# Attention in pairs of heads and one normalisation of the gates for all PEER heads, in a transformer block on one core

## Chip, core and metric

The kernel runs on one core of a Trainium2 chip. Its engines are TensorE (PE, with its weight loads as PEld), VectorE (DVE), ScalarE (ACT), GpSimd (POOL) and the DMA queues that SyncE (SP), ACT and POOL issue to. Each engine works through its own list of instructions in order and waits on semaphores for the others. The metric is the device time of one execution in microseconds.

## What is computed

One block on 512 tokens of width 1024, all in float32. An adaptive modulation, a combined input projection, a pooling mixer (group A) and sparse attention (group B), then PEER: each token looks up 128 single-neuron experts of 16384 (8 heads times 16).

```python
def block(j):                      # attention, 128 queries
    ...
    score = einsum('bqh,bqhs->bqs', wib, relu(dots));  _, sel = top_k(score, 128)
    logits = einsum('bqhd,bqkhd->bqhk', qb, kg) * scale - slopes * dist
    p = softmax(where(valid, logits, NEG));  return einsum('bqhk,bqkhd->bqhd', p, vg)

def block(xb):                     # PEER, 128 tokens
    q = (xb @ wq).reshape(128, 8, 2, 128);  s = einsum('thpd,hpnd->thpn', q, sub_keys)
    s1, i1 = top_k(s[:, :, 0], 16);  s2, i2 = top_k(s[:, :, 1], 16)
    top_s, pos = top_k(all sums of s1 and s2, 16);  eid = the expert numbers at pos
    g = softmax(top_s);  a = gelu(einsum('td,thkd->thk', xb, u_tab[eid]))
    return einsum('thk,thkd->td', g * a, v_tab[eid])
```

## The kernel before

The tokens are four tiles of 128. A first stage computes modulation and all projections. Then, for each tile, a "front" of 71 pieces is worked: 10 pieces for the key selection scores (none in tile 0), 17 for the top 128 keys, 12 for attention (from `ATT`), 11 that close attention and form h2 (from `END`), and 21 for the choice of experts (from `PEER`). Every engine runs its own part of piece i through its own `front_piece(j, i)`.

Tile 0's front stands alone, with other work of the first stage set between its pieces (`BEHIND_FIRST`: the index queries, `qi_block`, and the pooled half of the projection, `pool_proj` on PE and `take_x1` on ACT, for each tile). After it the main loop runs over 512 slots s, 128 for each tile. In slot s:

- POOL gathers, for each of 128 rows, one expert's u and v row (8 KB) into one of seven buffers (L525). It may do so when PE has read the buffer's last content (`v_used`). The first gather of a tile waits for `experts_ready`, which the transpose of the expert numbers gives (L1356). The fifth of all waits for `x1_made` (all pooled halves computed), the sixth for `x1_saved` (all of them stored to HBM).
- DVE forms the dot products with h2 (L1388), ACT their gelu (L1023) and then `lhs` (L1032), the gates times gelu spread over the rows; PE multiplies with v (L817). In two slots of four PE and ACT also prepare the next row of h2 (L801, L1015).
- After its own part of slot s each engine works the pieces of the next tile's front that `behind` gives to that slot. Of a tile's slots, 28 to 44 have attention pieces, 68 to 114 PEER pieces; the last tile's slots have none. Tile j attends to 128(j+1) keys.

Attention of one head, in pieces `ATT + h` and after: PE computes the logits into bank A (L671); DVE adds the bias and takes the row minimum (L1240, `biased`); ACT takes the exponential (L939, `expd`); PE transposes it (L683, `probT`); ACT copies the transpose (L949, `probT_taken`); PE multiplies with v (L692, `pv_done`). There are two buffers of each kind, for even and odd heads. The exponential and gelu need different ACT tables, so between two slots an exponential comes with a table load ahead of it, and the next gelu with another.

The choice of experts goes in four groups of two heads: scores (L739), top 16 of each side (`top_of_blocks`), top 16 of the sums (`top_sums`, which also puts the sums less their maximum in `gates`, `gate_in`), and `pick`, which finds the expert numbers. ACT exponentiates the group's gates in the last piece of four (L974, `gate_exp`), `pick` sums and normalises them (L1347 to L1349), then writes `eid` (L1351); after the last group both `eid` and `gates` are transposed (L1356, L1357).

## Time and profile before

| | us |
|---|---|
| median of 3 runs (lowest, highest) | 1696.96 (1694.98, 1697.17) |
| the profiled execution | 1701.39 |
| its span, first to last instruction | 1699.5 |
| busy: PE, DVE, ACT, POOL | 1224.5, 1126.6, 593.9, 655.4 |
| mean granted clock of TensorE, as a share of 2.4 GHz | 0.84 |

The busy times are sums over the whole span, and no engine is busy throughout. How the span divides is read from the chain of work that ended last, and from windows, which give each engine's busy time, the granted clock and the DMA rate in one stretch. In a timeline row the time in brackets is how long the engine sat idle before the instruction, and what released it.

### The profile page before, as it was taken

To read this page: it belongs to the slowest core of one execution; us is meant where nothing else is said; L and a number is where in the kernel's file an instruction comes from. 1 tells how busy PE (TensorE), PEld (TensorE's weight loads), DVE (VectorE), ACT (ScalarE), POOL (GpSimd) and SP (SyncE) were. 2 spreads that over 40 slices of the span, in tenths; PEclk is the share of its full clock that TensorE was granted. 3 is DMA by queue.
4 is the path that set the end of the run, shared out by engine and by line. 5 is a ranking of instruction groups with operands and counts; after the bars stand their busy time and mean duration, and the time that the engine had idled before them with its cause. 6 is when DMAs were issued, how large, how long until landed. Compare 5 with 4: busy or idle time off the path is not lost.

```text
span 1699.5 us, 24565 instructions
## 1 busy us (share of the span) xinstructions
PE 1224.5 (72%) x8613; PEld 466.8 (27%) x8613; DVE 1126.6 (66%) x2912; ACT 593.9 (35%) x1599; POOL 655.4 (39%) x522
## 2 busy tenths in 40 slices
PE   3999599866877766778777757677787556656665
PEld 2454257411323431113234411132243111111110
DVE  4577737567465997774568977855689854545444
ACT  3022020134733343338333433383334332332332
POOL 0002200055345335442453345525543355555552
PEclk9899789978789997767899978789989787777766
DMA  9883530199999999998999999989999999999997
GB/s 338 313 331 119 179 125 24 66 422 421 372 406 421 419 396 390 421 420 321 389 421 421 381 385 423 421 348 386 421 416 384 369 422 421 421 420 421 421 421 315
DMA packets 109362, 608.90 MB, mean 358 GB/s; under 512 B 11432, under 2 KB 15736, under 8 KB 43192
## 3 DMA queue, kind: packets, MB, share of 16 engines
q0 software_dynamic: 73728, 536.90, 77.5%
q1 hardware_dynamic: 31752, 61.77, 10.1%
q10 hardware_dynamic: 3760, 8.65, 1.3%
q8 instruction: 70, 1.15, 0.3%
q14 instruction: 52, 0.43, 0.1%
HBM read 600.60 MB, written 6.55 MB: 357 GB/s over the span
## 4 chain that ended last, share of the span: by engine, by line
DMA 36%; PE 31%; DVE 18%; issue 7%; ACT 7%; POOL 1%; SPq 0%; DVEq 0%; ACTq 0%; POOLq 0%
DMA ring<-in_peer_uv,eidT 33%; PE H L801 7%; PE acc L817 7%; PE A L609 5%; DVE ring L1388 5%; PE B L749 3%; DVE wq_sb L1103 2%; PE acc L778 2%; ACT L1023 1%; ACT lhs L1032 1%; ACT L939 1%; PE A L709 1%; DVE prT L1299 1%; DMA ring<-in_w_in 1%; DMA ring<-in_ada_w 1%
## 5 line engine op out<-in xcount | busy, mean ns | idle before, releaser
L525 POOL DMA_INDIRECT ring<-in_peer_uv,eidT x512 | 636.0, 1242 | 863.6 <-PE acc L817 678.4
L1388 DVE SCALAR_TENSOR_TENSOR ring<-ring,hrow 128x1024 f32<-128x1024 f32 x512 | 617.4, 1223 | 352.1 <-DMA ring<-in_peer_uv,eidT 251.7
L817 PE MATMUL acc<-ring,lhs 128*32 128x256 f32 x4096 | 389.0, 463 | 407.8 <-ACT lhs L1032 403.3
L801 PE MATMUL H<-front,cst 32*32 32x512 f32 x2048 | 351.9, 765 | 6.4 <-ACT hrow L1015 1.9
L817 PEld LDWEIGHTS acc<-ring,lhs 128*32 128x32 f32 x4096 | 89.0, 118 | 819.7 <-ACT lhs L1032 738.6
L1023 ACT ACTIVATE gel<-dots 128x1 f32<-128x1 f32 x512 | 102.6, 200 | 570.8 <-DVE ring L1388 568.2
L1015 ACT ACTIVATE hrow<-H 128x512 f32<-128x512 f32 x256 | 151.5, 592 | 192.3 <-PE H L801 190.0
L1032 ACT ACTIVATE lhs<-gmask,gel 128x4 f32<-128x4 f32 x512 | 154.1, 301 | 19.2 <-DVE gmask L1363 1.4
L749 PE MATMUL B<-tile_in,wq_sb 128*128 128x128 f32 x1024 | 134.7, 289 | 0.0
L749 PEld LDWEIGHTS B<-tile_in,wq_sb 128*128 128x128 f32 x1024 | 126.1, 201 | 19.4 <-issue 18.9
L801 PEld LDWEIGHTS H<-front,cst 32*32 32x32 f32 x2048 | 43.4, 115 | 143.8 <-issue 71.3
L508 POOL TENSOR_TENSOR ring<-ring,wq_sb 128x1024 f32<-128x1024 f32 x1 | 2.4, 2423 | 159.3 <-ACT wout_sb L912 159.3
L609 PE MATMUL A<-ring 128*128 128x512 f32 x128 | 58.8, 617 | 5.8 <-DMA ring<-in_w_in 5.8
L1240 DVE CUSTOM_DVE_ANT_0 lg<-shared,A 128x128 f32<-128x128 f32 (+3 forms) x32 | 15.6, 488 | 66.3 <-PE A L671 66.2
L609 PE MATMUL A<-front,ring 128*128 128x512 f32 x128 | 59.0, 617 | 0.0
L1023 ACT ACT_TABLE_LOAD x37 | 47.5, 1283 | 0.7
L1103 DVE SCALAR_TENSOR_TENSOR wq_sb<-wq_sb,modc 128x256 f32<-128x256 f32 x70 | 45.0, 717 | 0.0
L1388 DVE DVE_READ_ACCUMULATOR ring<-ring,hrow 128x1 f32 x512 | 42.2, 82 | 0.0
L671 PE MATMUL A<-keysT,tile_in 64*128 64x128 f32 (+3 forms) x64 | 34.1, 637 | 7.7 <-DMA tile_in<-spill 7.4
L609 PEld LDWEIGHTS A<-ring 128*128 128x128 f32 x128 | 24.9, 199 | 35.3 <-issue 29.5
L709 PE MATMUL A<-wout_sb,prT 128*128 128x512 f32 x64 | 33.3, 672 | 1.3 <-ACT prT L956 1.3
L609 PEld LDWEIGHTS A<-front,ring 128*128 128x128 f32 x128 | 24.8, 198 | 28.9 <-issue 28.9
(193 smaller groups left out, 1082.6 us busy)
## 6 DMA issues: line engine op xcount, KB each, us to landing
ring<-in_ada_w SPq DMA_DIRECT2D x6, 2048.0 KB, 16.9
wq_sb<-in_ada_w SPq DMA_DIRECT2D x5, 2048.0 KB, 12.8
wq_sb<-in_peer_wq SPq DMA_DIRECT2D x4, 2048.0 KB, 16.0
ring<-in_peer_uv,eidT POOLq DMA_INDIRECT x512, 13.7
ring<-in_w_in SPq DMA_DIRECT2D x3, 2048.0 KB, 8.6
front<-in_w_in SPq DMA_DIRECT2D x2, 2048.0 KB, 10.7
shared<-in_sub_t ACTq DMA_DIRECT2D x4, 1024.0 KB, 9.8
wq_sb<-in_x SPq DMA_DIRECT2D x4, 512.0 KB, 6.7
```

The lines of the kernel that those rows point to most:

```text
L525: pool.indirect_dma_start(uvbuf[t % NB], None, peer_uv[0], bass.IndirectOffsetOnAxis(ap=eidT[:, j % 2, at:at + 1], axis=0),).then_inc(uv_l ...
L609: last = mm(o, mine, every, start=(k == 0), stop=(k == KT - 1))
L671: mm(A[h % 2][:, 0:W], qT[o:o + HD, (h // 2) * P:(h // 2 + 1) * P], keysT[o:o + HD, h // 2, 0:W], start=True, stop=True).then_inc(logits, 1)
L709: last = mm(A[half][:, :], attT[:, k * P:(k + 1) * P], wout_sb[:, k, half * 512:(half + 1) * 512], start=(k == 0), stop=(k == 3))
L749: last = mm(B[:, b * P:(b + 1) * P], wq_sb[:, g, k, b * P:(b + 1) * P], h2T[:, k * P:(k + 1) * P], start=(k == 0), stop=(k == KT - 1))
L801: last = mm(H[rows, :], ident[rows, at:at + 1].broadcast_to([32, 32]), front[rows, 1 + j % 2, half * 512:(half + 1) * 512], start=True, st ...
L817: last = mm(acc[k % 2][32 * c4:32 * c4 + 32, 0:256], lhs[:, g % 2, n % 8, :], vbuf[s % NB][:, 256 * c4:256 * c4 + 256], start=(s % 32 == 0 ...
L1015: fn(hrow[:, n % 2, half * 512:(half + 1) * 512], H[:, :], ACT.Copy).then_inc(h_copied, 1)
L1023: fn(gel[:, at:at + 1], dots[:, at:at + 1], ACT.Gelu).then_inc(gelu_done, 1)
L1032: fn(lhs[:, g % 2, r8, r8:32:8], gmask[:, 32 * g + token_of(n % 32), :], ACT.Copy, scale=gel[:, at:at + 1]).then_inc(lhs_ready, 1)
L1103: ins = v.scalar_tensor_tensor(out=o, in0=w[:, k, cut], scalar=scol[:, k:k + 1], in1=o, op0=ALU.mult, op1=ALU.add)
L1388: v.scalar_tensor_tensor(out=buf, in0=buf, scalar=1.0, in1=hrow[:, n % 2, :], op0=ALU.mult, op1=ALU.mult, accum_out=dots[:, s % DB:s % DB ...
```

## The change

Attention's pieces are worked in pairs. An even piece e holds, on PE, the logits of heads e and e+1, then the transposes of the two heads before them; on ACT the copies of those transposes. An odd piece holds the bias step of both heads on DVE, both exponentials on ACT, and the products with v on PE. The waits name the later head of the pair where they once named each head.

ACT exponentiates the gates of all eight heads in one instruction over 128 columns, in the piece behind the last group. DVE no longer waits for it in `pick`; after the last group it transposes the expert numbers, then waits, sums, takes the reciprocal, normalises all 128 columns, and transposes the gates.

```diff
@@ tensor: front_piece
-                        if h >= 2:
-                            pe.wait_ge(biased, 8 * j + h - 1)
...
+                    if e % 2 == 0 and e < 8:
+                        if e >= 2:
+                            pe.wait_ge(biased, 8 * j + e)
...
+                        for h in (e, e + 1):
+                            o = HD * (h % 2)
+                            mm(A[h % 2][:, 0:W], ...).then_inc(logits, 1)
+                    if e % 2 == 0 and 2 <= e < 10:
+                        if e >= 4:
+                            pe.wait_ge(probT_taken, 8 * j + e - 2)
...
+                        for h in (e - 2, e - 1):
+                            pe.wait_ge(expd, 8 * j + h + 1)
+                            for b in range(j + 1):
+                                last = nc.tensor.transpose(T[h % 2][:, b * P:(b + 1) * P], pr[:, h % 2, b * P:(b + 1) * P], ident)
+                            last.then_inc(probT, 1)
+                    if e % 2 == 1 and 3 <= e < 11:
...
+                        for h in (e - 3, e - 2):
+                            pe.wait_ge(probT_taken, 8 * j + h + 1)
...
@@ scalar: front_piece
-                        act.wait_ge(biased, n + 1)
-                        if n >= 2:
-                            act.wait_ge(probT, n - 1)
...
+                    e = i - ATT
+                    if e % 2 == 1 and e < 8:
+                        if 8 * j + e > 1:
+                            act.wait_ge(probT, 8 * j + e - 1)
...
+                        for h in (e - 1, e):
+                            act.wait_ge(biased, 8 * j + h + 1)
+                            fn(pr[:, h % 2, 0:W], lg[:, h % 2, 0:W], ACT.Exp, ...).then_inc(expd, 1)
+                    if e % 2 == 0 and 2 <= e < 10:
...
+                        for h in (e - 2, e - 1):
+                            act.wait_ge(probT, 8 * j + h + 1)
+                            fn(prT[:, h % 2, 0:W], T[h % 2][:, 0:W], ACT.Copy).then_inc(probT_taken, 1)
...
-                    if b == 3 and g >= 1:
-                        act.wait_ge(gate_in, 4 * j + g)
-                        g2 = gates[:, 32 * (g - 1):32 * g]
-                        fn(g2, g2, ACT.Exp).then_inc(gate_exp, 1)
+                    if b == 3 and g == 4:
+                        act.wait_ge(gate_in, 4 * j + 4)
+                        fn(gates[:, :], gates[:, :], ACT.Exp).then_inc(gate_exp, 1)
@@ vector: front_piece and pick
-                        dve.wait_ge(logits, n + 1)
-                        if n >= 2:
-                            dve.wait_ge(expd, n - 1 if h else 8 * j)
+                    if e % 2 == 1 and e < 8:
+                        if 8 * j + e > 1:
+                            dve.wait_ge(expd, 8 * j + e - 1)
+                        for h in (e - 1, e):
+                            dve.wait_ge(logits, 8 * j + h + 1)
...
-                g3 = gates[:, 32 * g:32 * g + 32].rearrange("p (h k) -> p h k", h=2)
-                dve.wait_ge(gate_exp, 4 * j + g + 1)
-                step(after().reduce_sum(gsum[:, 0:2], g3, AX_X))
-                step(after().reciprocal(grec[:, 0:2], gsum[:, 0:2]))
-                step(after().tensor_tensor(g3, g3, grec[:, 0:2].unsqueeze(2).broadcast_to([P, 2, PK]), ALU.mult))
...
                     tell(after().transpose(eidT[:, j % 2, :], eid[:, :]), experts_ready, j + 1)
-                    step(v.transpose(gatesT[:, :], gates[:, :]))
+                    g3 = gates[:, :].rearrange("p (h k) -> p h k", h=8)
+                    dve.wait_ge(gate_exp, j + 1)
+                    step(v.reduce_sum(gsum, g3, AX_X))
+                    step(after().reciprocal(grec, gsum))
+                    step(after().tensor_tensor(g3, g3, grec.unsqueeze(2).broadcast_to([P, 8, PK]), ALU.mult))
+                    step(after().transpose(gatesT[:, :], gates[:, :]))
```

How the order on the engines changes is shown at three places. First VectorE at the end of tile 0, from the last sum for the expert numbers (`csel`) to the first dot product of the main loop; before:

```order
L1344 TENSOR_REDUCE csel<-prT 128x32 [waits dve_step]
L1347 TENSOR_REDUCE small<-gates 128x2 [waits dve_step,gate_exp]
L1348 RECIPROCAL small<-small 128x2 [waits dve_step]
L1349 TENSOR_TENSOR gates<-gates,small 128x32 [waits dve_step]
L1351 SCALAR_TENSOR_TENSOR eid<-csel 128x32 [waits dve_step,h2_ready]
L1356 STREAM_TRANSPOSE eidT<-eid 128x128 [waits dve_step]
L1357 STREAM_TRANSPOSE gatesT<-gates 128x128
L1363 TENSOR_TENSOR gmask<-gatesT,cst 128x512 [waits dve_step,x1_made]
```

and with the change:

```order
L1341 TENSOR_REDUCE csel<-prT 128x32 [waits dve_step]
L1343 SCALAR_TENSOR_TENSOR eid<-csel 128x32 [waits dve_step,h2_ready]
L1348 STREAM_TRANSPOSE eidT<-eid 128x128 [waits dve_step]
L1351 TENSOR_REDUCE small<-gates 128x8 [waits gate_exp]
L1352 RECIPROCAL small<-small 128x8 [waits dve_step]
L1353 TENSOR_TENSOR gates<-gates,small 128x128 [waits dve_step]
L1354 STREAM_TRANSPOSE gatesT<-gates 128x128 [waits dve_step]
L1360 TENSOR_TENSOR gmask<-gatesT,cst 128x512 [waits dve_step,x1_made]
```

The wait for `gate_exp` stood ahead of the expert numbers; now it stands behind their transpose.

Second ScalarE in tile 1's attention, behind a slot's `lhs`; before, two heads:

```order
L939 ACT_TABLE_LOAD [waits probT]
L939 ACTIVATE shared,small<-lg,small 128x256 [waits biased]
L949 ACTIVATE prT<-T0 128x256 [waits pv_done,pscores,probT]
L1023 ACT_TABLE_LOAD
L1023 ACTIVATE gel<-dots 128x1 [waits u_used]
L1032 ACTIVATE lhs<-gmask,gel 128x4 [waits v_used,gelu_done]
L1015 ACTIVATE hrow<-H 128x512 [waits h_made]
L939 ACT_TABLE_LOAD [waits probT]
L939 ACTIVATE shared,small<-lg,small 128x256 [waits biased]
L949 ACTIVATE prT<-T1 128x256 [waits pv_done,pscores,probT]
L1023 ACT_TABLE_LOAD
```

and with the change, two heads:

```order
L938 ACT_TABLE_LOAD [waits biased]
L938 ACTIVATE shared,small<-lg,small 128x256 [waits probT]
L938 ACTIVATE shared,small<-lg,small 128x256 [waits biased]
L1020 ACT_TABLE_LOAD
L1020 ACTIVATE gel<-dots 128x1 [waits u_used]
L1029 ACTIVATE lhs<-gmask,gel 128x4 [waits v_used,gelu_done]
L1012 ACTIVATE hrow<-H 128x512 [waits h_made]
L947 ACTIVATE prT<-T0 128x256 [waits probT,pv_done]
L947 ACTIVATE prT<-T1 128x256 [waits probT]
L1020 ACTIVATE gel<-dots 128x1 [waits u_used]
```

Two exponentials now share a load and the return to gelu, and two copies stand together in a piece of their own.

Third TensorE in tile 0's attention; before, two heads:

```order
L671 MATMUL A0<-keysT,tile_in 128x128 [waits biased]
L683 MATMUL T0<-cst,shared 128x128 [waits probT_taken,expd]
L692 MATMUL B<-vals,prT 128x64 [waits probT_taken]
L671 MATMUL A1<-keysT,tile_in 128x128 [waits biased]
L683 MATMUL T1<-cst,shared 128x128 [waits probT_taken,expd]
L692 MATMUL B<-vals,prT 128x64 [waits probT_taken]
```

and with the change, two heads:

```order
L671 MATMUL A0<-keysT,tile_in 128x128 [waits biased]
L671 MATMUL A1<-keysT,tile_in 128x128
L683 MATMUL T0<-cst,shared 128x128 [waits expd,probT_taken]
L683 MATMUL T1<-cst,shared 128x128 [waits expd]
L691 MATMUL B<-vals,prT 128x64 [waits probT_taken] x2
```

The products (`B<-vals,prT`) used to be those of two heads before the transposes ahead of them; now they are those of the same two heads.

## Rows read from the trace of the kernel before

**Rows 1.** The page: the span, and the chain that ended last by engine.
```profile
span 1699.5 us, 24565 instructions
...
DMA 36%; PE 31%; DVE 18%; issue 7%; ACT 7%; POOL 1%; SPq 0%; DVEq 0%; ACTq 0%; POOLq 0%
```

**Rows 2.** Windows: us, busy of PE, PEld, DVE, ACT, POOL; clock, DMA share, GB/s.
```profile
413.70:461.80 48.10, 38.75 (x248) 14.02 (x244) 24.04 (x53) 39.35 (x79) 17.24 (x15) 0.72 0.97 382
...
522.80:654.40 131.60, 95.99 (x864) 48.22 (x861) 113.45 (x362) 49.71 (x136) 54.43 (x48) 0.90 1.00 408
...
753.50:806.40 52.90, 44.75 (x261) 16.63 (x258) 25.07 (x51) 40.24 (x77) 14.78 (x15) 0.70 0.89 340
...
868.70:1000.20 131.50, 97.31 (x864) 48.73 (x860) 113.57 (x363) 49.70 (x136) 54.88 (x48) 0.90 1.00 404
...
1099.40:1151.10 51.70, 41.21 (x284) 17.21 (x280) 26.04 (x51) 41.84 (x77) 14.80 (x15) 0.87 0.90 349
...
1212.70:1345.70 133.00, 97.02 (x868) 48.05 (x864) 113.36 (x362) 49.68 (x136) 54.87 (x48) 0.90 0.99 396
...
1443.00:1485.60 42.60, 28.54 (x221) 5.06 (x216) 21.77 (x37) 13.10 (x43) 23.02 (x17) 0.74 1.01 421
```

**Rows 3.** Timeline of VectorE: start us, us, operation, idle before it and releaser.
```profile
321.03 0.68 DVE L1344 TENSOR_REDUCE csel<-prT 128x32 f32<-128x512 f32 x1
333.09 0.19 DVE L1347 TENSOR_REDUCE small<-gates 128x2 f32<-128x32 f32 x1 [11.38 <-ACT gates L974]
...
333.81 0.19 DVE L1351 SCALAR_TENSOR_TENSOR eid<-csel 128x32 uint32<-128x32 f32 x1
```

**Rows 4.** The chain that ended last, around 331 us: start us, us, what.
```profile
330.43 0.87 PE acc L780 x2
331.33 1.09 ACT ring L1000 x2
...
332.83 0.24 ACT gates L974
...
335.25 7.27 DMA ring<-in_peer_uv,eidT
```

**Rows 5.** Timeline of ScalarE, the copy that completes the first row of h2.
```profile
335.37 0.60 ACT L1015 ACTIVATE hrow<-H 128x512 f32<-128x512 f32 x1 [1.18 <-PE H L801]
```

**Rows 6.** A DMA issue: times, KB each, median us from issue to landing.
```profile
x_pooled<-ring ACTq DMA_DIRECT2D x3, 512.0 KB, 2.6
```

**Rows 7.** Timeline of all engines at the last group of tile 0.
```profile
305.51 1.16 PE L739 MATMUL A<-shared,prT 128*128 128x128 f32 x8 [0.69 <-ACT prT L981]
...
307.88 0.89 DVE L1298 MAX8 topv<-A 128x8 f32<-128x128 f32 x4
```

**Rows 8.** Timeline of TensorE in tile 0's attention.
```profile
216.93 0.47 PE L683 MATMUL T<-cst,shared 128*128 128x128 f32 x1
...
217.65 0.79 PE L671 MATMUL A<-keysT,tile_in 64*128 64x128 f32 x2
```

**Rows 9.** Timeline of ScalarE in the same stretch.
```profile
217.50 0.40 ACT L939 ACTIVATE shared<-lg,small 128x128 f32<-128x128 f32 x1 [0.79 <-PE T L683]
...
217.90 0.26 ACT L949 ACTIVATE prT<-T 128x128 f32<-128x128 f32 x1
```

**Rows 10.** Groups of instructions, table loads: count, busy us, mean ns, idle before.
```profile
L1023 ACT ACT_TABLE_LOAD x37 | 47.5, 1283 | 0.7
...
L939 ACT ACT_TABLE_LOAD x24 | 30.8, 1283 | 0.4
```

**Rows 11.** Timeline of ScalarE in tile 3's attention, one head.
```profile
1139.98 0.72 ACT L939 ACTIVATE shared<-lg,small 128x512 f32<-128x512 f32 x1
...
1140.70 0.58 ACT L949 ACTIVATE prT<-T 128x512 f32<-128x512 f32 x1
```

**Rows 12.** Timeline of TensorE there: logits of one head, at either clock.
```profile
1126.49 1.65 PE L671 MATMUL A<-keysT,tile_in 64*128 64x512 f32 x2
...
1139.29 1.12 PE L671 MATMUL A<-keysT,tile_in 64*128 64x512 f32 x2
```

More of the change, by code:

```diff
@@ L658, in front_piece @@
                 elif ATT <= i < END:
-                    h = i - ATT
-                    if h < HEADS:
-                        if h == 0:
-                            if j == 0:
-                                item_left(pe, ITEMS - 2)
-                                item_left(pe, ITEMS - 1)
-                                pe.wait_ge(tile_loaded, 16)
-                            else:
-                                pe.wait_ge(relu_done, 8 * j)
-                        if h >= 2:
-                            pe.wait_ge(biased, 8 * j + h - 1)
-                        o = HD * (h % 2)
-                        mm(A[h % 2][:, 0:W], qT[o:o + HD, (h // 2) * P:(h // 2 + 1) * P], keysT[o:o + HD, h // 2, 0:W],
-                           start=True, stop=True).then_inc(logits, 1)
@@ L673, in front_piece @@
-                    if 2 <= h < HEADS + 2:
-                        h -= 2
-                        pe.wait_ge(expd, 8 * j + h + 1)
-                        if h < 2:
+                    e = i - ATT
+                    if e % 2 == 0 and e < 8:
+                        if e >= 2:
+                            pe.wait_ge(biased, 8 * j + e)
+                        elif j == 0:
+                            item_left(pe, ITEMS - 2)
+                            item_left(pe, ITEMS - 1)
+                            pe.wait_ge(tile_loaded, 16)
+                        else:
+                            pe.wait_ge(relu_done, 8 * j)
+                        for h in (e, e + 1):
+                            o = HD * (h % 2)
+                            mm(A[h % 2][:, 0:W], qT[o:o + HD, (h // 2) * P:(h // 2 + 1) * P], keysT[o:o + HD, h // 2, 0:W],
+                               start=True, stop=True).then_inc(logits, 1)
@@ L677, in front_piece @@
+                    if e % 2 == 0 and 2 <= e < 10:
+                        if e >= 4:
+                            pe.wait_ge(probT_taken, 8 * j + e - 2)
+                        elif j == 0:
                             pe.wait_ge(turn_taken, TURNS)
-                            if j >= 1:
-                                pe.wait_ge(h2_ready, 2 * j)
-                        else:
-                            pe.wait_ge(probT_taken, 8 * j + h - 1)
-                        for b in range(j + 1):
-                            last = nc.tensor.transpose(T[h % 2][:, b * P:(b + 1) * P], pr[:, h % 2, b * P:(b + 1) * P], ident)
@@ L684, in front_piece @@
-                        last.then_inc(probT, 1)
-                        h += 2
-                    if h >= 4:
-                        h -= 4
-                        pe.wait_ge(probT_taken, 8 * j + h + 1)
-                        if h == 0 and j >= 1:
-                            pe.wait_ge(att_read, j)
-                        for b in range(j + 1):
-                            last = mm(B[:, h * HD:(h + 1) * HD], prT[:, h % 2, b * P:(b + 1) * P],
-                                      vals[:, b, h * HD:(h + 1) * HD], start=(b == 0), stop=(b == j))
-                        last.then_inc(pv_done, 1)
+                        else:
+                            pe.wait_ge(h2_ready, 2 * j)
@@ new lines, in front_piece @@
+                        for h in (e - 2, e - 1):
[4 more added lines that the diff above has]
+                    if e % 2 == 1 and 3 <= e < 11:
+                        if e == 3 and j >= 1:
+                            pe.wait_ge(att_read, j)
+                        for h in (e - 3, e - 2):
+                            pe.wait_ge(probT_taken, 8 * j + h + 1)
+                            for b in range(j + 1):
+                                last = mm(B[:, h * HD:(h + 1) * HD], prT[:, h % 2, b * P:(b + 1) * P],
+                                          vals[:, b, h * HD:(h + 1) * HD], start=(b == 0), stop=(b == j))
+                            last.then_inc(pv_done, 1)
```

31 lines of the change are left out of this document (11 added, 20 removed).

## The prediction, made before the changed kernel ran

> **What bounds the kernel now.** I read the page first: a span of 1699.5 us, whose closing chain is 36% DMA, 31% TensorE (PE), 18% VectorE (DVE) and 7% ScalarE (ACT) [rows 1]. So no engine is the bound throughout; the chain in order of time says where each one is. Up to about 331 us it is PE (tile 0 is prepared with nothing beside it), then a short hand-over, and from 335.25 us the 512 gathers of 1.05 MB each [rows 4]. The reader is to see two regimes.
>
> In the second the rate is the measure. Where nothing of the next tile runs beside the gathers (1443.0 to 1485.6 us) it is 421 GB/s [rows 2], so a gather costs 128 x 8192 B / 421 GB/s = 2.49 us, and 512 of them 1275 us. A stretch at a lower rate has lost length x (1 - rate/421). I cut each tile's 128 slots where the pieces of the next tile change kind. In attention (slots 28 to 45): 48.1 us at 382, 52.9 at 340, 51.7 at 349 GB/s give 4.5 + 10.2 + 8.8 = 23.5 us lost. In the PEER pieces (slots 68 to 115): 131.6 at 408, 131.5 at 404, 133.0 at 396 give 4.1 + 5.3 + 7.9 = 17.3 us [rows 2]. These two sums cap what the change can win in the hidden tiles: whatever it takes off ACT, the clock cannot gain more there.
>
> In the first regime one wait stands out: DVE ends the expert choice of the last group at 321.03 + 0.68 = 321.7 us and then idles 11.38 us for the exponential of the gates [rows 3]. ACT is not computing; it stands in order behind the copies of tile 3's pooled half, which wait for PE until 331.3, and issues the exponential at 332.83 [rows 4]. Only then come the expert numbers (333.81) and the first gather, 1.44 us after them (335.25) [rows 3, 4].
>
> **Part 1: the gates leave the way to the expert numbers (start of the gathers).** The last group no longer waits for ACT before `eid` is made. Also gone from each earlier group are three small DVE operations, 333.09 to 333.81 = 0.72 us [rows 3]. The last group begins at 307.88 although its scores are complete at 305.51 + 1.16 = 306.67, so it is DVE that is late there, and it can begin about 1.1 us earlier [rows 7]. `eid` then starts at 321.7 + 0.1 - 1.1 = 320.7, the first gather at 322.1. What is late next? Gathers 0 to 3 wait for nothing else, by the code. Gather 4 waits for `x1_made`, complete when PE ends at 330.43 + 0.87 = 331.3 [rows 4], so it goes out at about 331.6. Gather 5 waits for the save of tile 3: issued at 331.33 + 1.09 = 332.4, landed 2.6 us later, 335.0 [rows 4, 6].
> The first gather took 7.27 us to land [rows 4]: now 329.4 instead of 342.5, 13.1 us earlier, the next three behind it at 2.49 us until 336.9, when gather 4 (out since 331.6) is under way. So the stream does not run dry. Off this goes what used to pass ahead of the first gather and now passes amid them: the load of a tile of x and that of the next queries, each as large as the save's 512 KB [rows 6], together 1.05 MB or 2.5 us. Head start: 13.1 - 2.5 = 10.6 us. Consumption: the first dot product needs its row of h2, complete at 335.37 + 0.60 = 336.0 [rows 5]. Its buffer is handed back near 339, when three gathers still stand in the queue, so the ring of seven is fed. The gates themselves now finish beside this: exponential at 332.8, four DVE steps, the spread mask near 335.2, ahead of 336.0. A stream that then runs at the DMA's pace carries the shift to the end. I take -10.6; bounds -13.1 (the loads cost nothing) and -4 (the stream pauses once for one unhidden landing, 7.3 us less what is queued).
>
> **Part 2: pairs in tile 0's attention, nothing beside it.** Before, one head costs 1.45 us of PE without a gap: transpose and product 216.93 to 217.65 = 0.72, logits 0.73 of their 0.79, whose end lies under the next transpose [rows 8]. The pair has the same PE work, but the product of a pair now follows its own transposes, and must wait for ACT's copy; before, it used the copy of two heads back. From a transpose's start (216.93) to ACT's next start (217.50) is 0.57 us, the copy takes 0.26 [rows 8, 9], and some 0.1 passes until PE starts: 0.9 us, of which the pair's two transposes, about a quarter us each, fill 0.5. A gap of 0.4 us, four times, = 1.6 us. All of it is on the path, since PE work follows up to 331 us. I take +1.6; bounds 0 and +3.
>
> **Part 3: the gates of the hidden tiles.** Table loads by the order: 74 before, 32 after. Each is 1283 ns with no idle time before it [rows 10], so 42 x 1.283 = 53.9 us leave ACT. The gates' share: 12 exponentials with a load, and the return to the gelu table behind each, become 3 of each: 18 loads, 23.1 us. On DVE 12 x 0.72 = 8.6 us becomes 3 sets over 128 columns, which I bound between 0.72 and 1.5 us each: 4 to 6.5 us off in all, in the stretch in which DVE is busy 113.5 of 131.6 us [rows 2]. Half of the 17.3 us there would be a great deal, since DVE's large work stays. I take -4; bounds 0 and -9.
>
> **Part 4: pairs in attention of the hidden tiles.** The other 24 loads (8 to 4 exponentials, 8 to 4 returns per tile): 10.3 us off ACT per tile, of 39.4 to 41.8 busy [rows 2]. Against it a new wait. Before, ACT copied in piece h+1 what PE had transposed in piece h. Now ACT copies in the very piece in which PE transposes, so it stands in order from its last `lhs` until PE has done that slot's product, two heads of logits and the first transposes; behind it wait the next gelu and `lhs`, and for these PE and the gathers' buffers. For 512 keys: logits 1.12 us a head at the full 2.4 GHz, 1.65 where the granted clock is at 1.2 [rows 12]. So a wait of 0.6 + 2 x 1.12 + 0.7 = 3.5 us, at the lower clock about 5, plus two copies, 1.0: 4.5 to 6. The other piece of a pair: 1.28 + 2 x 0.72 + 1.28 = 4.0 [rows 10, 11]. A pair costs ACT 8.5 to 10 in place of 2 x (1.28 + 0.72 + 0.58 + 1.28) = 7.7 us; the fourth pair has no logits behind it and the last copies are light, so per tile 33.4 to 38 against 31 plus the 4 or so of waiting that ACT did already. The saving and the wait cancel. With 256 keys (tile 1) the wait is about 1.5 us shorter, and the pair wins a little. I take +1.5 for the three tiles; bounds -12 (half of what is lost) and +15 (5 us a tile, the lower clock throughout).
> The Trainium skill, "ScalarE: Activation LUTs", section "What ACT_TABLE_LOAD costs", puts a switch at 1283 ns plus a drain of about 1380 ns. Here the load takes the same 1283 ns, but the rows leave no room for the drain (0.4 us idle before 24 loads) [rows 10]. By that page ACT would be freed of 42 x 2.66 = 112 us, an estimate; the sum above goes by the rows.
>
> **Sum.** -10.6 + 1.6 - 4 + 1.5 = -11.5 us. The profiled execution took 1701.39 us (span 1699.5), 4.4 above the median 1696.96; taken off the median: 1685.5 us.
>
> **The rivals.** (a) Loads win the attention stretch: ACT was busy 40 of 50 us there and the rate fell to 340, which speaks for it; the wait on PE speaks against. Half of the 23.5 us returns: -10.6 + 1.6 - 4 - 12 = -25, 1672 us.
> (b) Slower: the same-piece wait takes the place of the loads. It decides where PE is at 1.2 GHz: the tile 2 stretch has a mean of 0.70 and PE busy 44.8 of 52.9 us, the worst rate of all [rows 2]. Six to seven us per tile more, in three tiles (+20), against -10.6 + 1.6 - 3: +8, 1705 us. It beats the head start from 4 us a tile on.
> (c) The head start is mostly lost: a pause for gather 5 or for the queries' load (PE stands in slot 1 until it lands), so -4 in place of -10.6: about -5, 1692 us.
> (d) The loads cost more than their time on ACT, since each exponential breaks the chain gelu, `lhs`, product and with it the return of a buffer: both kinds of stretch go back toward 421 GB/s, 30 of their 40.8 us: -10.6 + 1.6 - 30 = -39, 1658 us. For it speaks that ACT's 53.9 us exceed the 40.8 lost; against it that in the PEER stretch DVE is the busier engine. The Trainium skill, same page, section "Table sets: the hidden batching unit", gives the rule to batch activation calls by set, which is what both halves of this change do.
>
> **How the numbers follow.** Forecast 0.55, (a) 0.20, (b) 0.09, (c) 0.12, (d) 0.04. Likeliest 1685.5. Range 1670 to 1694: it takes in (a) and (c), leaves out (b) and (d) and the rim of the rest. Faster by over 0.2% (3.4 us, about what a measurement of this kernel tells from none): the forecast, (a), (d) and most of (c), 0.87; within 0.2%: 0.04; slower: 0.09.
>
> **What would show it.** Part 1: the first gather near 322 to 324 us and the fifth some 5 us behind the fourth; slot 7 about 10 us earlier than before. Part 2: the attention of tile 0 from its first logits to its last product 13.3 us in place of 11.7. Part 3: fewer than 40 loads, the PEER stretches 1 to 2 us shorter each. Part 4: ACT idle behind PE's transposes 3 to 5 us, three times a tile, the attention stretches within 3 us of before. I am wrong if the first gather is still later than 330 us, or if an attention stretch moves by over 5 us.

## The result, and the profile after

The changed kernel takes 1675.05 us (median of 4 runs, 1673.8 to 1676.1) beside 1696.24 us for the kernel before on the same chip. The ratio is 0.9859, with a 95% interval of 0.9843 to 0.9876: 23.9 us faster (21.0 to 26.6), where 11.5 were forecast. The two medians are 21.2 us apart, at the low end of that interval. Direction and range held; the size is about twice the forecast, and the question is where the other 10 to 12 us come from.

The two profiled executions differ by 1701.39 - 1674.39 = 27.0 us, since the one of before lay some 5 us above its median. The stretches below are compared in these two traces. The page of the changed kernel shows the shorter span, and the mixture of its closing chain beside that of [rows 1], with less TensorE and more DMA:

```profile
span 1672.6 us, 24413 instructions
...
DMA 39%; PE 27%; DVE 18%; issue 8%; ACT 6%; POOL 2%; SPq 0%; DVEq 0%; ACTq 0%; POOLq 0%
```

The windows of the changed kernel, cut at the same slots as [rows 2] (busy PE, PEld, DVE, ACT, POOL; clock, DMA share, GB/s): attention of tiles 1 to 3 beside slots 28 to 45, PEER pieces beside slots 68 to 115, and as a first row of its own slots 0 to 7 of tile 0.

```profile
333.90:359.10 25.20, 15.50 (x104) 4.25 (x104) 12.72 (x25) 9.49 (x29) 9.57 (x9) 0.80 0.88 356
...
405.80:452.10 46.30, 35.53 (x260) 13.87 (x260) 24.45 (x53) 29.14 (x72) 18.73 (x15) 0.76 0.98 393
513.10:642.50 129.40, 98.35 (x864) 48.89 (x858) 112.00 (x353) 41.53 (x127) 53.55 (x48) 0.87 1.00 408
741.90:789.60 47.70, 35.73 (x276) 14.50 (x272) 25.30 (x51) 30.42 (x72) 18.45 (x15) 0.82 0.97 375
849.00:980.20 131.20, 100.03 (x868) 49.61 (x864) 112.01 (x353) 41.41 (x127) 55.30 (x48) 0.86 1.00 409
1079.20:1128.60 49.40, 37.61 (x296) 16.89 (x292) 26.09 (x51) 31.97 (x72) 17.66 (x15) 0.88 0.93 369
1188.90:1318.40 129.50, 98.50 (x864) 48.03 (x862) 111.96 (x353) 41.54 (x127) 54.08 (x48) 0.87 1.00 405
```

Slots 0 to 7 in the kernel before:

```profile
342.60:363.80 21.20, 15.65 (x96) 4.16 (x96) 12.98 (x24) 8.21 (x28) 11.27 (x8) 0.69 1.01 424
```

In the attention windows ACT has fallen by 10 us, as worked out. But PE has fallen too, by 3 to 9 us, and the forecast had not a microsecond of that. The rate went from 382, 340 and 349 to 393, 375 and 369 GB/s.

The groups of instructions of the changed kernel (count, busy us, mean ns, then idle before and releaser) name the PE work that went:

```profile
L671 PE MATMUL A<-keysT,tile_in 64*128 64x128 f32 (+3 forms) x64 | 17.1, 621 | 7.8 <-DMA tile_in<-spill 7.0 <-DVE small L1237 0.8
L1237 DVE CUSTOM_DVE_ANT_0 lg<-shared,A 128x128 f32<-128x128 f32 (+3 forms) x32 | 15.6, 487 | 48.2 <-issue 25.9 <-PE A L671 20.0
L938 ACT ACT_TABLE_LOAD x12 | 15.4, 1283 | 0.2
L947 ACT ACTIVATE prT<-T 128x128 f32<-128x128 f32 (+3 forms) x32 | 12.7, 436 | 33.7 <-PE T L683 33.6
```

The same two groups in the kernel before:

```profile
L671 PE MATMUL A<-keysT,tile_in 64*128 64x128 f32 (+3 forms) x64 | 34.1, 637 | 7.7 <-DMA tile_in<-spill 7.4 <-DVE small L1240 0.3
L1240 DVE CUSTOM_DVE_ANT_0 lg<-shared,A 128x128 f32<-128x128 f32 (+3 forms) x32 | 15.6, 488 | 66.3 <-PE A L671 66.2
```

The logits are 64 matmuls of the same mean length before and after (637 and 621 ns), yet PE is busy with them for half the time, 17.1 us in place of 34.1. Busy time is the union, so they now overlap in pairs. DVE's idle time ahead of the bias step fell from 66.3 to 48.2 us, and what of it ended with logits from 66.2 to 20.0. The timeline of TensorE in tile 3's attention shows one pair:

```profile
1102.76 1.13 PE L671 MATMUL A<-keysT,tile_in 64*128 64x512 f32 x4
1103.82 1.09 PE L683 MATMUL T<-cst,shared 128*128 128x128 f32 x8
```

Four matmuls, two heads, in 1.13 us; one head alone, two matmuls, took 1.12 us [rows 12]. The granted clock was the full 2.4 GHz in both rows. An even head's operands lie on partitions 0 to 63 and an odd head's on 64 to 127 (`o = HD * (h % 2)`). Before, a transpose and a product stood between the two heads of a pair; now they stand next to each other.

Cut at the same slots, with the start counted from the first logits of tile 0 (that start lies between 209.6 and 212.1 us in the traces of all kernels here):

| us | before | after | difference | forecast |
|-|-|-|-|-|
| tile 0's first logits to slot 28 | 202.3 | 196.2 | -6.1 | -9.0 |
| hidden attention, slots 28 to 67, three tiles | 337.6 | 324.0 | -13.6 | +1.5 |
| hidden PEER, slots 68 to 127, three tiles | 476.5 | 470.5 | -6.0 | -4 |

The rest of the 27.0 us is 1.7 ahead of the first logits and under 1 us, of either sign, in each of the other stretches. For the start, the timeline of VectorE in the changed kernel answers to [rows 3]:

```profile
317.81 0.67 DVE L1341 TENSOR_REDUCE csel<-prT 128x32 f32<-128x512 f32 x1
318.59 0.19 DVE L1343 SCALAR_TENSOR_TENSOR eid<-csel 128x32 uint32<-128x32 f32 x1
318.81 0.31 DVE L1348 STREAM_TRANSPOSE eidT<-eid 128x128 uint32<-128x128 uint32 x1
331.03 0.29 DVE L1351 TENSOR_REDUCE small<-gates 128x8 f32<-128x128 f32 x1 [11.91 <-ACT gates L971]
```

The wait for the gates is still there, 11.91 us, but the expert numbers are made ahead of it. The timeline of GpSimd shows the first gather, and the two that come late:

```profile
320.02 1.11 POOL L525 DMA_INDIRECT ring<-in_peer_uv,eidT  x1 [142.38 <-DVE eidT L1348]
...
329.43 0.94 POOL L525 DMA_INDIRECT ring<-in_peer_uv,eidT  x1 [4.56 <-PE acc L779]
340.26 0.94 POOL L525 DMA_INDIRECT ring<-in_peer_uv,eidT  x1 [9.90 <-DMA x_pooled<-ring]
```

And the chain of waits says what the sixth gather (number 5) waited for, and what PE waited for next (start us, us, what):

```profile
330.31 9.70 DMA x_pooled<-ring
340.02 0.32 SPq L472
...
340.38 4.27 DMA tile_in<-spill
344.65 0.04 issue
344.69 1.27 PE A L656 x4
```

The save of tile 3, 2.6 us long before [rows 6], took 9.70 us behind what was left of five gathers: 5.24 MB had been issued by then, and at 338 GB/s from 320.02 to 330.31 us at most 3.5 MB had moved. No gather could go out before it landed, and for 2.4 us the DMA engines had almost nothing to do:

```profile
320.02:330.31 10.29, 8.85 (x20) 3.72 (x20) 0.00 (x0) 1.31 (x3) 4.81 (x5) 1.00 0.86 338
...
337.90:340.26 2.36, 0.03 (x4) 0.00 (x0) 0.00 (x0) 0.12 (x1) 0.00 (x1) 1.00 0.03 7
...
320.02:405.80 85.78, 58.66 (x388) 13.84 (x388) 52.84 (x120) 28.29 (x85) 38.82 (x34) 0.79 0.96 390
```

Slots 0 to 7 ran at 356 GB/s with the DMA engines 0.88 busy, before at 424. Against 421 that is 25.2 x (1 - 356/421) = 3.9 us lost. Over the whole way from the first gather to slot 28 the kernel before took 78.45 us:

```profile
335.25:413.70 78.45, 46.03 (x360) 9.74 (x360) 51.72 (x117) 25.80 (x80) 47.43 (x34) 0.80 1.00 414
```

The changed kernel took 85.78 us at 390 GB/s, so it lost 6.3 us there against 421 where the kernel before lost 1.3.

### The profile page after: what moved, and what is told of

Read it like the earlier page. It is cut to its first block, busy times and chain, and to the rows that moved or that the text cites. A ratio compares the mean times of both kernels' runs of the same rounds, so it can differ in the third digit from the quotient of the medians.

```text
span 1672.6 us, 24413 instructions
## 1 busy us (share of the span) xinstructions
PE 1205.3 (72%) x8613; PEld 460.4 (28%) x8613; DVE 1120.8 (67%) x2876; ACT 536.5 (32%) x1545; POOL 662.8 (40%) x522
## 4 chain that ended last, share of the span: by engine, by line
DMA 39%; PE 27%; DVE 18%; issue 8%; ACT 6%; POOL 2%; SPq 0%; DVEq 0%; ACTq 0%; POOLq 0%
DMA ring<-in_peer_uv,eidT 35%; PE acc L816 6%; PE H L800 5%; DVE ring L1385 5%; PE A L609 5%; PE B L748 3%; DVE wq_sb L1100 2%; PE acc L777 2%; POOL ring L525 2%; ACT lhs L1029 1%; DMA ring<-in_w_in 1%; DVE prT L1296 1%; PE A L708 1%; DMA ring<-in_ada_w 1%; ACT gel L1020 1%
## 5 line engine op out<-in xcount | busy, mean ns | idle before, releaser
L525 POOL DMA_INDIRECT ring<-in_peer_uv,eidT x512 | 643.4, 1257 | 830.6 <-PE acc L816 643.7
L1237 DVE CUSTOM_DVE_ANT_0 lg<-shared,A 128x128 f32<-128x128 f32 (+3 forms) x32 | 15.6, 487 | 48.2 <-issue 25.9
L1224 DVE MAX8 small<-shared 128x8 f32<-128x256 f32 (+2 forms) x48 | 26.7, 557 | 0.1
L1225 DVE MATCH_REPLACE8 shared<-small,shared 128x256 f32<-128x256 f32 (+2 forms) x48 | 26.0, 542 | 0.0
## 6 DMA issues: line engine op xcount, KB each, us to landing
wq_sb<-in_ada_w SPq DMA_DIRECT2D x5, 2048.0 KB, 12.6
front<-in_w_in SPq DMA_DIRECT2D x2, 2048.0 KB, 10.6
```

The costliest lines, as they stand in the source:

```text
L525: pool.indirect_dma_start(uvbuf[t % NB], None, peer_uv[0], bass.IndirectOffsetOnAxis(ap=eidT[:, j % 2, at:at + 1], axis=0),).then_inc(uv_l ...
```

## Experiments

Each was timed beside the kernel before on the same chip, and its ratio is to that kernel. "Hidden attention" and "hidden PEER" are the sums of the table above, "start" its first row.

### The pairs alone, the gates alone

The first is the changed kernel with the gates as before (an exponential and three DVE operations per group, ahead of `eid`); the second the kernel before with the gates' part of the change.

```diff
 # pairs alone: against the changed kernel
-                    if b == 3 and g == 4:
-                        act.wait_ge(gate_in, 4 * j + 4)
-                        fn(gates[:, :], gates[:, :], ACT.Exp).then_inc(gate_exp, 1)
+                    if b == 3 and g >= 1:
+                        act.wait_ge(gate_in, 4 * j + g)
+                        g2 = gates[:, 32 * (g - 1):32 * g]
+                        fn(g2, g2, ACT.Exp).then_inc(gate_exp, 1)
...
```

> Attention in pairs alone, the gates as before (50 table loads). Theory P: two adjacent logits matmuls, one on array rows 0 to 63 and one on 64 to 127, run at the same time, so a pair takes the time of one head (1.13 us for 512 keys where one head took 1.12), and this with the 24 table loads gone gave the 13 us by which the hidden attention stretches of the changed kernel are shorter. Then this kernel takes about 1684 us (12 below before). Rival L: only the loads count; the same 12 below, but then logits apart cost nothing. By the sum on record (pairs worth +3.1 together) it would take 1699.

> The gates' part alone, attention head by head as before (56 table loads). If the two halves add up: start of the gathers about 8 us earlier by the eighth slot's pieces, and 1.5 to 2.5 us in each of the three hidden expert stretches: 1696 - 8 - 6 = about 1682 to 1686 us. If the halves do not add up (the same slack is won twice), under 1680.

Measured: pairs alone 0.9926 (0.9911 to 0.994), gates alone 0.9917 (0.9904 to 0.993). The two savings, 0.74% and 0.83%, add to 1.57%, against 1.41% (1.24 to 1.57) for the whole. Within the noise the halves add up. Pairs alone: start 201.6, hidden attention 325.4, hidden PEER 473.5. Gates alone: start 196.6, hidden attention 334.6, hidden PEER 470.8. So the start belongs to the gates, the attention to the pairs, and the half that was to cost 3 us (1.6 + 1.5) brings 12.6. The PEER stretches belong to the gates as well, though single traces blur it: over all traces of this document they take 473.5 to 477.1 us with the gates as before and 466.5 to 471.6 with one exponential.

### Only the wait moved

The kernel before, but the last group's gates are normalised behind `eid` and its transposition; the exponentials stay four per tile.

```diff
-                g3 = gates[:, 32 * g:32 * g + 32].rearrange("p (h k) -> p h k", h=2)
-                dve.wait_ge(gate_exp, 4 * j + g + 1)
...
+                def norm():
...
+                if g < 3:
+                    norm()
...
-                    step(v.transpose(gatesT[:, :], gates[:, :]))
+                    norm()
+                    step(after().transpose(gatesT[:, :], gates[:, :]))
```

> The kernel before with one edit on VectorE: in the last group of a tile the expert numbers are computed and transposed before the wait for the gates' exponential; four exponentials and all 74 table loads stay. If the gain of the gates' half at the start is the wait alone: first gather near 323 us, slot 28 about 5 us earlier than before, the hidden expert stretches unchanged: 1691 to 1693 us beside 1698 for the kernel before. If loads and small operations matter more: within 2 us of the kernel before.

Measured: 0.9961 (0.9947 to 0.9975); start 196.9, hidden PEER 477.1. The start is that of the gates alone (196.6) within 0.3 us, so all of its 5.4 to 5.7 us come from the one wait. The PEER stretches are as before, so their 6 us come from what this run leaves as it was: 18 table loads and the DVE operations of three groups per tile. Which of the two brings them no run here tells.

### The pair's logits: side by side, apart, and on the same rows

Three runs take the overlap apart. First, the changed kernel with the odd head's logits moved behind the transposes of the even head (from the second pair of each tile on); second, the kernel before with the logits of two heads issued together and nothing else changed:

```diff
 # apart: against the changed kernel
-                        for h in (e, e + 1):
+                        def lgt(h):
...
+                        lgt(e)
+                        if e == 0:
+                            lgt(e + 1)
...
+                            if h == e - 2 and e < 8:
+                                lgt(e + 1)
```

```diff
 # side by side alone: against the kernel before
-                        if h >= 2:
-                            pe.wait_ge(biased, 8 * j + h - 1)
...
+                        if h % 2 == 0:
+                            if h >= 2:
+                                pe.wait_ge(biased, 8 * j + h)
+                            for hh in (h, h + 1):
...
```

> The changed kernel, but on TensorE the transposes of a head stand between the logits of the pair (in three of four pairs of each tile), so that the two logits no longer stand next to each other; ScalarE and VectorE as in the changed kernel. Theory P: each such pair costs 0.7 us in tile 0 and 0.6 to 1.7 us in tiles 1 to 3, so 2 us at the start and, of 9 pairs x about 1 us, some 3 to 6 us more: 1679 to 1683 us. Rival L (only the table loads count): 1675 within 1 us.

> The kernel before, with one edit on TensorE: the logits of two heads stand next to each other; transposes, products, exponentials one head at a time and all 74 table loads stay. Theory P: TensorE saves 17 us of logits in all, 2 us of it in tile 0 without cover; ScalarE still bounds the hidden attention stretches, so 2 to 8 us: 1688 to 1694. Rival L: 1696 within 1, as no load is gone.

Measured: apart 0.9957 (0.9938 to 0.9977), side by side alone 0.9953 (0.994 to 0.9966). Their groups of logits, apart first, with its group of the copies, and then side by side alone (line L673 there):

```profile
L671 PE MATMUL A<-keysT,tile_in 64*128 64x128 f32 (+3 forms) x64 | 31.0, 634 | 8.1 <-DMA tile_in<-spill 7.3 <-DVE small L1242 0.8
...
L952 ACT ACTIVATE prT<-T 128x128 f32<-128x128 f32 (+3 forms) x32 | 13.9, 438 | 49.5 <-PE T L686 49.5
```

```profile
L673 PE MATMUL A<-keysT,tile_in 64*128 64x128 f32 (+3 forms) x64 | 20.3, 729 | 7.9 <-DMA tile_in<-spill 6.9 <-DVE small L1242 1.0
```

Apart, PE is busy 31.0 us with the logits (the first pair of a tile still overlaps), and hidden attention takes 341.0 us, 17.0 more than in the changed kernel; ACT's idle time behind the transposes is 49.5 us in place of 33.6. The ratios say the same, 0.9957 against 0.9859: some 16 us, where 4 to 8 were expected. Against the gates alone (334.6, ratio 0.9917) the pairs are now 6.4 us slower. That is the prediction's Part 4 with most of the overlap taken out: the new wait on ACT costs more than the 24 loads give.

Side by side alone is 0.47% (8 us) faster than the kernel before, with all its 74 loads. Hidden attention takes 331.7 us there; the three traces with that kernel's attention show 337.6, 334.6 and 334.1, so 2.4 to 5.9 us of it are won in these stretches. In the order of before the overlap is thus worth half of what it is worth in pairs, or less.

Traces of one and the same attention code differ, as these three do, and the granted clock differs with them. In slots 28 to 67 of the three tiles it was 0.83, 0.79 and 0.89 before, 0.85, 0.88 and 0.92 in the changed kernel, 0.84 in all three with the logits apart. PE's busy time there fell from 256.7 to 233.0 us, more than the logits' 17. How much of the 17 us between logits apart and adjacent is the overlap itself, and how much the clock that was granted beside it, no run separates.

The third separates the neighbourhood from the rows of the array. It is the changed kernel in which the odd head's logits are computed from the even head's rows; the odd heads' own logits are left out.

```diff
-                            o = HD * (h % 2)
+                            o = 0
```

> The changed kernel with the odd head's logits of each pair computed from the even head's rows of qT and kT, so that both matmuls of a pair stand next to each other on TensorE as in the changed kernel, but use the same 64 rows of the array; the odd heads' own logits are left out. Theory (a pair's two logits run at once because they lie on different rows of the array): L671 is busy about 31 to 34 us again (changed kernel 17.1), hidden attention takes 337 to 342 us (changed kernel 324.0), ratio to the kernel before 0.993 to 0.998. Rival (it is only that the two stand next to each other): L671 stays at 16 to 20 us and the time is the changed kernel's, ratio 0.986.

Measured: 0.9957 (0.9934 to 0.9981), the time of the logits apart; hidden attention 338.7. Its group of logits and two rows of its TensorE timeline:

```profile
L671 PE MATMUL A<-keysT,tile_in 64*128 64x128 f32 (+3 forms) x64 | 29.5, 598 | 7.4 <-DMA tile_in<-spill 7.0 <-DVE small L1237 0.4
...
1103.26 3.78 PE L671 MATMUL A<-keysT,tile_in 64*128 64x512 f32 x4
...
1116.76 1.98 PE L671 MATMUL A<-keysT,tile_in 64*128 64x512 f32 x4
```

The two heads still stand next to each other, and next to nothing overlaps: 1.98 us for two heads at a granted clock of 1.00, 3.78 at 0.50, both with 512 keys. Beside that stand 1.13 us for a pair on different rows at 1.00 (changed kernel) and 2.08 at 0.50 (side by side alone). So it is the rows: two matmuls of 64 rows run at once if one lies on rows 0 to 63 and the other on 64 to 127, and not if both lie on the same. The Trainium skill, "TensorE: Matmul & The Clock Gate", section "Part 3: Packing small matmuls — row/col tiling", states that tiles of the array on different row groups work at the same time. The traces agree, 1.13 us for two heads against 1.12 for one.

### Table loads put back

The changed kernel with a one-element gelu between the two exponentials of a pair in tiles 1 to 3, which puts 24 table loads back, and 12 gelus of 0.20 us.

```diff
+                            if j >= 1 and h == e - 1:
+                                fn(small[:, 100 + e:101 + e], cst[:, 0:1], ACT.Gelu)
```

> The changed kernel, but in tiles 1 to 3 a gelu of one column stands between the two exponentials of a pair, which brings back 24 table loads (30.8 us of ScalarE, 56 loads in all); TensorE's order stays. Theory P (the adjacent logits carry the gain and ScalarE has slack while it waits for the transposes): 3 to 7 us over the changed kernel. Rival L (the loads carry it): 13 us or more over it.

Measured: 1.009 (1.0074 to 1.0106), some 40 us above the changed kernel, and slower than the kernel before; hidden attention 364.1 us, 40.1 above the changed kernel's. One piece in ScalarE's timeline:

```profile
1112.79 0.72 ACT L938 ACTIVATE shared<-lg,small 128x512 f32<-128x512 f32 x1
1113.42 0.19 ACT L938 ACTIVATION_READ_ACCUMULATOR shared<-lg,small 128x1 f32 x1
1113.62 1.28 ACT L941 ACT_TABLE_LOAD   x1
1114.92 0.20 ACT L941 ACTIVATE small<-cst 128x1 f32<-128x1 f32 x1
1115.13 1.28 ACT L938 ACT_TABLE_LOAD   x1
1116.42 0.72 ACT L938 ACTIVATE shared<-lg,small 128x512 f32<-128x512 f32 x1
```

The second exponential starts 3.0 us behind the start of the first one's accumulator read (1113.42 to 1116.42), in the changed kernel 0.1 us behind it. Twelve pairs by 2.9 us are 35 of the 40 us. The expectation of 3 to 7 us, drawn from the loads and the wait having cancelled in the prediction, is refuted: in the paired order ACT's time in the attention stretch counts in full or more. Whether the remaining 5 us are the granted clock (0.79, 0.83 and 0.85 in the three stretches, against 0.85, 0.88 and 0.92) or slots that slip further is not settled.

### The head start that was lost again

Two edits at slot 1. In the first SP loads the next tile's queries ahead of its x, so that they do not wait for the save; in the second, the saves are also counted apart, so that gather 5 and the load of x wait for the first save alone and only gather 6 for the later ones.

```diff
 # queries first: against the changed kernel
+            for b in range(2):
+                sp.wait_ge(qi_saved[b], 32)
+            load_queries(1)
             load_x(1)
-            load_queries(1)
```

```diff
 # saves counted apart: besides, at SP's load of x, at gathers 5 and 6, and at ACT's save
-                    sp.wait_ge(x1_saved, 16 * (NT - 1))
+                    sp.wait_ge(x1_first, 16)
...
-                    pool.wait_ge(x1_saved, 16 * (NT - 1))
+                    pool.wait_ge(x1_first, 16)
+                if t == 6:
+                    pool.wait_ge(x1_saved, 16 * (NT - 2))
...
-                    act.dma_start(x_pooled[j], x_raw[:, j, :]).then_inc(x1_saved, 16)
+                    act.dma_start(x_pooled[j], x_raw[:, j, :]).then_inc(x1_first if j == 1 else x1_saved, 16)
```

> The changed kernel with one edit on SyncE's queue: the load of tile 1's queries goes out before the load of x, so no longer behind the save of tile 3's pooled half, which lands only at 340.0 us there because it shares the DMA engines with the early gathers. If TensorE's wait of 6.8 us for these queries is what cut the head start from 8.8 us at slot 0 to 4.7 at slot 8: that wait gone, 1 to 3 us less than the changed kernel (the sixth gather still waits for the save). If only the sixth gather's wait counts: the same time within 1 us.

> As the last, and tile 1's save has a semaphore of its own, so that the load of its x and the sixth gather wait for that one alone (issued near 284 us); the seventh gather waits for the other two saves. One more gather and the 0.5 MB of x pass before 340 us: 3 to 5 us less than the changed kernel, 1670 to 1673 by the scale of 1696 before.

Measured: queries first 0.985 (0.983 to 0.987), no different from the changed kernel's 0.9859. PE's first scores of tile 1 start 5 us earlier (339.66 against 344.69), slot 8 comes 2.2 us earlier, and by slot 28 nothing is left (start 196.9 against 196.2): PE's wait was beside the lack of data, not its cause. Saves counted apart 0.983 (0.9813 to 0.9846), start 193.5, 2.7 us less, where 3 to 5 were expected. GpSimd's timeline there:

```profile
331.38 0.94 POOL L531 DMA_INDIRECT ring<-in_peer_uv,eidT  x1 [0.30 <-issue]
340.66 1.43 POOL L531 DMA_INDIRECT ring<-in_peer_uv,eidT  x1 [8.34 <-DMA x_pooled<-ring]
```

One more gather is out before the pause, and one gather is 2.49 us of the DMA engines' time, which answers to the 2.7 us. The pause itself only moved on to gather 6. So the save's landing behind the gathers costs the start at least these 2.7 us. That it makes up all of the 5.0 us lost on the way to slot 28 is likely and not shown, as no run here took the pause away altogether.

### Transposes ahead of the logits

ACT's 33.6 us behind PE's transposes contain the pair's logits, which stand ahead of them in PE's order. Here the transposes stand first in the even pieces of tiles 1 to 3, alone and together with the saves counted apart; the changed kernel ran beside them on the same chip.

```diff
...
+                    for part in ((lgts, turns_of) if j == 0 else (turns_of, lgts)):
+                        part()
```

> The changed kernel with PE's transposes ahead of the pair's logits in the even pieces of tiles 1 to 3. Theory (ScalarE's waits behind those transposes are on the path of the hidden attention, as the added table loads were): of the 33.6 us that the row of L947 shows behind L683 10 to 18 go, hidden attention takes 314 to 319 us (changed kernel 324.0), ratio 0.980 to 0.983. Rival (what ScalarE gains there PE loses, since logits and the exponentials behind them come later by the same): hidden attention 322 to 326 us, ratio 0.985 to 0.987.

> The two changes of the runs before together: transposes first in the even pieces and the save of tile 3 in pieces. Each acts in its own stretch, so the gains should add: the start of slot 28 about 2.7 us earlier than in the changed kernel, and the hidden attention as in the run with the transposes first. If that one gains 5 to 10 us the ratio is 0.977 to 0.981; if it gains nothing, 0.983 to 0.985.

> The changed kernel unaltered, on the same chip as the three others of this call, as their reference: ratio 0.984 to 0.988 to the kernel before, hidden attention 322 to 326 us.

Measured: transposes first 1668.15 us (1664.8 to 1670.0), 0.981 (0.9785 to 0.9835); both edits 1668.49 us (1662.8 to 1674.2), 0.9808 (0.9781 to 0.9835); the changed kernel 1672.07 us (1669.7 to 1677.7), 0.9846 (0.982 to 0.9872). The group of the copies with the transposes first:

```profile
L951 ACT ACTIVATE prT<-T 128x128 f32<-128x128 f32 (+3 forms) x32 | 12.6, 435 | 24.2 <-PE T L685 24.1
```

The wait is 24.1 us against 34.2 in the trace of the changed kernel taken beside it, and hidden attention 316.5 against 320.5 (322 to 326 were expected of the latter). The medians are 3.9 us apart and the two sets of runs overlap by a quarter of a microsecond, but the intervals of the ratios overlap widely. Taken against each other on this chip, 24 of the 25 pairs of one run of each have the transposes first faster: a gain of some 4 us is likely, at the low end of what was expected. Of the second edit's 3 us nothing shows on top. Its trace has the start shorter by 1.9 us (194.6 against 196.5), but its hidden attention took 327.0 us at a granted clock of 0.84, against 0.86 in the other two. With runs spread over 11 us it says neither that the gains add nor that they don't. Either version is 1.9% faster than the kernel before; over the changed kernel its 0.4% is likely and no more.

## Why the prediction was right and wrong

**Where the time is.** The split into a first regime on PE and a second on the gathers held. So did the cap of 23.5 us on the attention stretches: their three windows became 9.3 us shorter (152.7 to 143.4). It left out slots 46 to 67, where the rest of the 13.6 us was won.

**Part 1, right in mechanism, half of the size lost.** The first gather went out at 320.02, 15.2 us earlier than before, 13.5 without the 1.7 by which this run's first stage was shorter (forecast 13.1). But "Gather 5 waits for the save of tile 3 ... landed 2.6 us later" took the landing of idle DMA engines for one behind gathers: 9.70 us. "So the stream does not run dry" was wrong for that reason. The way from the first gather to slot 28 is 7.3 us longer than before: 5.0 are lost rate, and the other 2.3 are 1.0 MB more to move, the two loads for which 2.5 us were taken off. At slot 28 the start is 6.1 us shorter, 5.8 without Part 2's share, and 5.4 to 5.7 where the gates or the wait alone were changed, against 10.6 forecast. Rival (c)'s pause came true inside the forecast; its price for the head start, -4, was nearer than the 10.6.

**Part 2, wrong in the term of the logits.** Forecast 13.3 us from tile 0's first logits to its last product, measured 11.4 (before 11.7). The gap behind ACT's copy is there (0.15 and 0.21 us in the rows below, against the 0.4 taken), but "the pair has the same PE work" is false. In TensorE's timeline of the changed kernel both heads take what one took:

```profile
212.81 1.11 PE L691 MATMUL B<-vals,prT 128*128 128x64 f32 x4 [0.15 <-ACT prT L947]
213.85 0.80 PE L671 MATMUL A<-keysT,tile_in 64*128 64x128 f32 x4
214.58 0.69 PE L683 MATMUL T<-cst,shared 128*128 128x128 f32 x2
215.48 1.11 PE L691 MATMUL B<-vals,prT 128*128 128x64 f32 x4 [0.21 <-ACT prT L947]
```

And the trace of before had shown it, in the one place where two heads' logits stood side by side. Two rows of its TensorE timeline, the first for two heads, the second for one:

```profile
211.35 0.80 PE L671 MATMUL A<-keysT,tile_in 64*128 64x128 f32 x4 [7.38 <-DMA tile_in<-spill]
...
213.63 0.79 PE L671 MATMUL A<-keysT,tile_in 64*128 64x128 f32 x2
```

A count of x4 beside x2 at the same duration was the whole answer, a few microseconds ahead of [rows 8].

**Part 3, right.** Forecast -4 within 0 to -9, measured -6.0; 32 loads in all, as the order said.

**Part 4, the step that failed.** It priced the wait as "0.6 + 2 x 1.12 + 0.7 = 3.5 us". The term 2 x 1.12 was the wrong one: the two heads' logits cost 1.13 us together, not 2.24. The waits in tile 3 that have logits in them were 4.52, 1.95 and 1.95 us, and over the three tiles nine such waits had a mean of 2.7. Two of ScalarE's rows:

```profile
1095.46 1.09 ACT L947 ACTIVATE prT<-T 128x512 f32<-128x512 f32 x2 [4.52 <-PE T L683]
...
1104.57 1.08 ACT L947 ACTIVATE prT<-T 128x512 f32<-128x512 f32 x2 [1.95 <-PE T L683]
```

With the logits apart the same wait was 1.95 + 0.98 = 2.93 us. In ScalarE's timeline of that run:

```profile
1117.01 0.60 ACT L952 ACTIVATE prT<-T 128x512 f32<-128x512 f32 x1 [1.95 <-PE T L686]
...
1118.59 0.60 ACT L952 ACTIVATE prT<-T 128x512 f32<-128x512 f32 x1 [0.98 <-PE T L686]
```

So of the 1.55 us between 3.5 and 1.95 about 1.0 is the second head's logits, and the rest was priced too high. "1.65 where the granted clock is at 1.2" misread its row too: the clock's mean in it was 0.64, and one head at 0.50 throughout took 2.07 us (logits apart, 1101.21).

The overlap takes 17 us of busy time off PE (34.1 to 17.1), which Part 4 did not have at all. Hidden attention goes from 337.6 us to 334.6 with the gates alone (-3.0; two traces of the changed kernel differ by 3.5), to 341.0 with the pairs and their logits apart (+6.4), and to 324.0 with the logits side by side (-17.0): together the -13.6 that stand where +1.5 was forecast, beyond the bound of -12. The balance of the wait against the loads came near enough (+6.4 for +1.5, inside its bounds); no run takes the two apart.

Between the two traces the change is 27.0 - 11.5 = 15.5 us larger than forecast: 15.1 in the hidden attention, 2.0 in the hidden PEER and 1.3 outside the table, less the 2.9 by which the start fell short. That the ratio gives 12.4 and not 15.5 is the profiled run of before, which lay some 5 us above its median. So it is the mis-sized logits that carry the difference, with what the granted clock added beside them.

**The rivals.** (a) gave 1672 us, close to the time measured, for a reason that the runs do not bear out: with the loads gone and the logits apart the attention stretches did not win but lost. Once the new wait and the overlap are there the loads do count, as putting them back showed. (b)'s mechanism exists, at 6.4 us instead of 20, and the overlap more than made up for it. (c)'s came true in part. (d)'s claim that loads cost more than their ACT time is what putting them back showed for the paired order, 40 us for 30.8 us of loads and 2.4 of gelus. For the order of before it is not shown: there 24 loads went only together with the new wait, and in the PEER stretches 18 loads (23.1 us) and the small DVE operations together brought 6 us.

## What to carry to other kernels

Before you price two small matmuls moved next to each other as two, look at which partitions their operands lie on: here those on halves 0 to 63 and 64 to 127 ran at once, and a transpose over all 128 rows set between them undid it. In a timeline, compare counts at equal durations. A small save or load keeps its idle price only while nothing large is in flight; if a change starts a stream earlier, every small transfer that the stream depends on has to be priced behind it.

## What the runs showed of the hardware that was not expected

- Two matmuls of 64 rows by 512 columns in f32, one on each half of the rows: 1.13 us for two heads, 1.12 for one; both on the same half 1.98.
- A 512 KB save to memory: 2.6 us alone, 9.70 us behind gathers of which at least 1.7 MB had yet to move.
- 24 table loads (30.8 us) and 12 one-element gelus put back between the exponentials of the pairs cost 40 us.
